# Attention turns with keys turned in place in a ring of three half-sample blocks, and a new order of work

**Profiler page.** The page is one execution under the profiler, slowest core; times in us unless marked ns, Lnnn a source line. Parts: engine busy times, 40 slices in busy tenths (PEclk is TensorE's granted clock), DMA queues, the critical chain, the costliest instruction groups (busy, mean ns, idle before and its releaser), DMA issues. The chain is left out here.

```text
span 1666.0 us, 33341 instructions
## 1 busy us (share of the span) xinstructions
PE 1411.2 (85%) x13819; PEld 943.8 (57%) x13819; DVE 619.8 (37%) x1466; ACT 366.7 (22%) x954; POOL 111.7 (7%) x187
## 2 busy tenths in 40 slices
PE   5999878788889587777748999999889769999995
PEld 3434545456556455544536766666567546676674
DVE  3225167766511310100125778877810401111112
ACT  1011244544421100000003333443310110100011
POOL 0001102322210100000020000000000000000001
PEclk9999968777879588898978999999889779999997
DMA  9367348987861589999992445555240769999983
GB/s 315 136 248 252 126 133 272 313 291 247 315 240 37 190 296 396 397 386 397 392 283 66 112 146 161 162 169 180 100 138 1 293 220 394 396 384 388 383 321 115
DMA packets 198631, 407.74 MB, mean 245 GB/s; under 512 B 14632, under 2 KB 101401, under 8 KB 198425
## 3 DMA queue, kind: packets, MB, share of 16 engines
q1 hardware_dynamic: 163760, 333.21, 55.2%
q0 software_dynamic: 14880, 48.98, 8.8%
q10 hardware_dynamic: 19836, 23.36, 4.7%
HBM read 363.86 MB, written 41.64 MB: 243 GB/s over the span
## 5 line engine op out<-in xcount | busy, mean ns | idle before, releaser
L1453 PE MATMUL four<-ring,arena 128*32 128x256 f32 x4096 | 260.7, 410 | 67.3 <-issue 65.7
L1453 PEld LDWEIGHTS four<-ring,arena 128*32 128x32 f32 x4096 | 167.2, 118 | 152.1 <-issue 100.3
L1984 PE MATMUL four<-xnT,ring 128*128 128x320 f32 x768 | 215.9, 435 | 0.0
L1984 PEld LDWEIGHTS four<-xnT,ring 128*128 128x128 f32 x768 | 142.5, 190 | 62.0 <-issue 8.0
L1473 PE MATMUL bank<-ring,arena 128*32 128x256 f32 x2560 | 144.8, 380 | 5.1 <-issue 2.7
L1576 DVE TENSOR_TENSOR arena<-arena,four 128x128 f32<-128x128 f32 x64 | 18.5, 289 | 319.5 <-ACT arena L1519 319.5
L1473 PEld LDWEIGHTS bank<-ring,arena 128*32 128x32 f32 x2560 | 96.5, 110 | 43.4 <-issue 9.6
L1519 ACT ACTIVATE arena<-four 128x128 f32<-128x128 f32 x64 | 17.8, 278 | 333.6 <-PE four L1453 333.6
L766 DVE STREAM_TRANSPOSE ring<-ring 128x1024 f32<-128x1024 f32 x64 | 76.3, 1225 | 39.3 <-PE four L866 16.1
L808 POOL DMA_DIRECT2D ring<-in_cache_v x128 | 69.1, 540 | 223.0 <-issue 210.3
L343 PE MATMUL four<-ring,xnT 128*128 128x512 f32 x160 | 72.8, 611 | 0.0
(11 more groups left out here) (406 smaller groups left out, 1923.3 us busy)
## 6 DMA issues: line engine op xcount, KB each, us to landing
ring<-in_w_expert_down SPq DMA_DIRECT2D x32, 2048.0 KB, 12.8
ring<-in_w_expert_gate SPq DMA_DIRECT2D x32, 2048.0 KB, 13.6
ring<-in_w_expert_up SPq DMA_DIRECT2D x32, 2048.0 KB, 19.2
ring<-in_cache_k SPq DMA_DIRECT2D x128, 256.0 KB, 4.5
ring<-in_cache_v POOLq DMA_DIRECT2D x128, 256.0 KB, 5.8
ring<-in_w_in_even SPq DMA_DIRECT2D x9, 2048.0 KB, 15.9
ring<-in_w_in_odd SPq DMA_DIRECT2D x16, 1024.0 KB, 9.5
ring<-in_w_in_odd SPq DMA_DIRECT2D x16, 512.0 KB, 10.6
```

What stands on the lines that cost most here:

```text
L1453: mm = pe.matmul(bank[2 + s][pair_rows(p), 0:256].rearrange("p (q n) -> p q n", q=2), x_in[par][:, k, 32 * s:32 * s + 32], w[:, :, k, P * ...
L1984: mm = pe.matmul(bank[c % 3][:, 0:NT], w[:, k, P * (c % 4):P * (c % 4) + P], xnT[:, k, 0:NT], start=(k == 0), stop=(k == KC - 1))
```

**Timings so far.**

| what | value |
|---|---|
| median of three runs | 1675.9 us (1669.13 to 1676.91) |
| profiled execution: own time, span | 1667.68 us, 1666.0 us |
| mean granted clock of TensorE | 0.891 |
| TensorE matmul / VectorE / ScalarE busy | 85% / 37% / 22% of the span |
| scores of sample 0 begin; of sample 7 | 207.2 us; 429.6 us |
| output projection begins | 478.0 us |
| DMA share, 340 to 400 us | 0.77, at 256 GB/s |

**Reference program.**

```python
k_past = pool_k[page_table[:, :n_full * ppb]].astype(F32).reshape(db, n_full, MOBA_BLOCK, nh, hd)
kbar = jnp.mean(k_past, axis=2)
gate = jnp.einsum('bthd,bnhd->bthn', qf, kbar)
_, sel = lax.top_k(gate, n_sel)
...
s_sel = jnp.einsum('bthd,bthjkd->bthjk', qf, k_sel) * scale
...
s = jnp.concatenate([s_sel.reshape(db, t, nh, n_s), s_own], axis=-1)
p = jax.nn.softmax(s, axis=-1)
o = jnp.einsum('bthjk,bthjkd->bthd', p[..., :n_s].reshape(s_sel.shape), v_sel)
```

**Modification.** Keys: slots 3, 4 and 5 become a ring of three blocks of half a sample (four units each). A unit is turned in place. Half 0 of sample b + 2 is loaded when sample b's scores are done and half 0 of sample b + 1 is turned; half 1 of b + 1 when the scores of b are done. The scores read their pages from two of the three blocks.

Prompt head: all of its products use bank 6; its mask, exponentials, turning and outputs run a turn after its scores. Retention: the first state product moves behind the scores, the sums ahead of the values, the second state product behind the second turning of probabilities. Of the output projection's weights, none is loaded ahead of the last scores.

```diff
-        k_unit = [ring[:, 3, 1024 * i:1024 * i + 1024] for i in range(4)]
-        kT = ring[:, 4:6, :].rearrange("p s n -> p (s n)")
-        kT_of = kT.rearrange("p (g c i) -> p g c i", g=N_PAGES, c=16)
+        K_BLOCKS = 3
+        k_blocks = ring[:, 3:3 + K_BLOCKS, :]
+        k_pages = k_blocks.rearrange("p s (g c i) -> p s g c i", g=8, c=16)
+        def half_block(b, half):
+            return (2 * b + half) % K_BLOCKS
+        def key_unit(b, u):
+            at = 1024 * (u % 4)
+            return k_blocks[:, half_block(b, u // 4), at:at + 1024]
+        def unit_loaded(u):
+            return ("k0_loaded", 128) if u < 4 else (f"k{u - 3}_loaded", 32)
...
-            i = UNITS * b + u
-            dve.wait_ge(sem(f"k{u % 4}_loaded"), 32 * (i // 4 + 1))
-            wait_pos(dve, "s_done", b)
-            dve.transpose(kT[:, 1024 * u:1024 * u + 1024], k_unit[u % 4]).then_inc(sem("kt_turned"), 1)
+            name, n = unit_loaded(u)
+            dve.wait_ge(sem(name), n * (b + 1))
+            dve.transpose(key_unit(b, u), key_unit(b, u)).then_inc(sem("kt_turned"), 1)
...
+            for b in range(DEC_BATCH):
+                sp.wait_ge(sem("s_done"), b + 1)
+                if b + 1 < DEC_BATCH:
+                    load(b + 1, 4, 5, 6, 7)
+                if b + 2 < DEC_BATCH:
+                    sp.wait_ge(sem("kt_turned"), UNITS * (b + 1) + 4)
+                    load(b + 2, 0, 1, 2, 3)
...
 # TensorE, one turn
                 ret.scores(b)
-                ret.states(b, 0)
                 scores(b)
                 if last:
-                    prompt.outputs(b - 1)
+                    prompt.turn(b - 1)
                 ret.outputs(b)
                 if last:
+                    prompt.outputs(b - 1)
                     turn_probs(b - 1, 0)
-                ret.states(b, 1)
+                ret.states(b, 0)
+                ret.sums(b)
                 if last:
                     values(b - 1, 0)
                     turn_probs(b - 1, 1)
-                ret.sums(b)
-                prompt.scores(b)
+                ret.states(b, 1)
                 if last:
                     values(b - 1, 1)
-                prompt.turn(b)
                 if b + 1 < DEC_BATCH:
                     own_scores(b + 1)
                 if last:
                     turn_outputs(b - 1)
+                prompt.scores(b)
...
 # VectorE, one turn
                 ret.scale(b)
                 if last:
+                    prompt.mask(b - 1)
                     ret.out(b - 1)
                 keys(b + 1, 0, 1)
+                if last:
+                    prompt.probs(b - 1)
+                keys(b + 1, 2, 3)
+                maxima(b, 0)
                 ret.update(b, 0)
-                maxima(b, 0)
-                keys(b + 1, 2)
                 maxima(b, 1)
                 ret.update(b, 1)
                 if b + 1 < HEADS:
                     ret.spread(b + 1)
                 offsets(b)
-                keys(b + 1, 3, 4)
-                prompt.mask(b)
-                keys(b + 1, 5, 6)
-                prompt.probs(b)
-                if last:
-                    normalise(b - 1)
-                keys(b + 1, 7)
+                keys(b + 1, 4, 5, 6, 7)
                 if b + 1 < DEC_BATCH:
                     own_mask(b + 1)
                 if last:
+                    normalise(b - 1)
                     outputs(b - 1)
```

More of the change, by code:

```diff
@@ L504, in scores @@
                 pe = self.pe
-                wait_pos(pe, "pm_T_taken", h)
+                wait_pos(pe, "ret_root", h)
                 b, r, j = bank[4], rows(h), h // 2
@@ L515, in states @@
                     pe.wait_ge(sem("k_spread"), h + 1)
-                    wait_pos(pe, "pm_max", h)
+                    wait_pos(pe, "pm_out", h)
                 else:
@@ L525, in outputs @@
                 pe, rv, rk = self.pe, q_tok["rv"], q_tok["rk"]
-                wait_pos(pe, "pm_out", h)
+                wait_pos(pe, "ret_out", h)
                 b, s, v, kd = bank[5], sc_sb, slice(DV * h, DV * h + DV), slice(HD * h, HD * h + HD)
@@ L672, in turn @@
                 pe.wait_ge(sem("pm_probs"), h + 1)
-                pe.wait_ge(sem("ret_root"), h + 1)
                 for i in range(3):
-                    mm = pe.transpose(bank[4][:, P * i:P * i + P], pm_s[:, P * i:P * i + P], ident[:, :])
+                    mm = pe.transpose(bank[6][:, P * i:P * i + P], pm_s[:, P * i:P * i + P], ident[:, :])
                 mm.then_inc(sem("pm_T"), 1)
@@ L680, in outputs @@
                 pe.wait_ge(sem("pm_T_taken"), h + 1)
-                pe.wait_ge(sem("ret_out"), h + 1)
-                o, v = bank[5], slice(HD * h, HD * h + HD)
+                o, v = bank[6], slice(HD * h, HD * h + HD)
                 pe.matmul(o[rows(h), 0:2 * P], mv[:, 0, v], pm_T[:, 0:2 * P], start=True, stop=False)
@@ L724, in pm_take_turned @@
             wait_pos(act, "pm_o", h)
-            own.step_to(act.copy(pm_T, bank[4][:, 0:3 * P]), sem("pm_T_taken"), h + 1)
+            own.step_to(act.copy(pm_T, bank[6][:, 0:3 * P]), sem("pm_T_taken"), h + 1)
         def pm_take_outputs(act, own, h):
             act.wait_ge(sem("pm_o"), h + 1)
-            own.step_to(act.copy(catT[rows(h), 8 + h // 2, 0:SEQ], bank[5][rows(h), 0:SEQ]), sem("pm_out"), h + 1)
+            own.step_to(act.copy(catT[rows(h), 8 + h // 2, 0:SEQ], bank[6][rows(h), 0:SEQ]), sem("pm_out"), h + 1)
         def load_consts(act):
@@ L749, in build @@
         UNITS = 8
-        k_unit = [ring[:, 3, 1024 * i:1024 * i + 1024] for i in range(4)]
         v_quarter = [ring[:, i // 2, 2048 * (i % 2):2048 * (i % 2) + 2048].rearrange("p (k n) -> p k n", k=4) for i in range(4)]
-        kT = ring[:, 4:6, :].rearrange("p s n -> p (s n)")
-        kT_of = kT.rearrange("p (g c i) -> p g c i", g=N_PAGES, c=16)
+        K_BLOCKS = 3
[8 more added lines that the diff above has]
+            return ("k0_loaded", 128) if u < 4 else (f"k{u - 3}_loaded", 32)
         probs = part(0, 2, PAST_LEN, of=ring[:, 2, :])
-        W_OUT_SLOTS = (3, 4, 5)
+        W_OUT_SLOTS = (4, 3, 5)
         def pair_rows(j):
@@ L761, in turn_keys @@
         def turn_keys(dve, b, u):
-            i = UNITS * b + u
-            dve.wait_ge(sem(f"k{u % 4}_loaded"), 32 * (i // 4 + 1))
-            wait_pos(dve, "s_done", b)
-            dve.transpose(kT[:, 1024 * u:1024 * u + 1024], k_unit[u % 4]).then_inc(sem("kt_turned"), 1)
+            name, n = unit_loaded(u)
+            dve.wait_ge(sem(name), n * (b + 1))
+            dve.transpose(key_unit(b, u), key_unit(b, u)).then_inc(sem("kt_turned"), 1)
         def first_keys_dve(dve):
             for u in range(UNITS):
-                dve.wait_ge(sem("proj_done"), 13 if u < 4 else 18)
                 turn_keys(dve, 0, u)
@@ L811, in keys_sp, with load @@
         def keys_sp(sp):
[L812 to L824, removed]
+            def load(b, *units):
+                for u in units:
+                    name, n = unit_loaded(u)
+                    page_loads(sp, "cache_k", key_unit(b, u).rearrange("p (k n) -> p k n", k=2), 2 * (UNITS * b + u), name)
+            sp.wait_ge(sem("proj_done"), 10)
+            load(0, 0, 1, 2, 3)
+            sp.wait_ge(sem("proj_done"), 13)
+            load(0, 4, 5, 6, 7)
+            sp.wait_ge(sem("turned"), 4)
+            load_state(sp, 0)
+            sp.wait_ge(sem("proj_done"), 18)
+            sp.wait_ge(sem("kt_turned"), 4)
+            load(1, 0, 1, 2, 3)
+            for b in range(DEC_BATCH):
[5 more added lines that the diff above has]
+                    load(b + 2, 0, 1, 2, 3)
+                if b % 2 == 1 and b + 1 < DEC_BATCH:
+                    store_state(sp, b // 2)
+                    load_state(sp, b // 2 + 1)
             w_out_sp(sp)
@@ L828, in w_out_sp @@
         def w_out_sp(sp):
-            for i, (s, producer, n) in enumerate(((3, "kt_turned", UNITS * DEC_BATCH), (4, "s_done", DEC_BATCH), (5, "s_done", DEC_BATCH))):
-                sp.wait_ge(sem(producer), n)
+            for i, s in enumerate(W_OUT_SLOTS):
                 sp.dma_start(slot_f[s], d["w_out_even"][0][512 * i:512 * i + 512, :].rearrange("(k p) n -> p k n", p=P))\
@@ L860, in scores @@
                 wait_pos(pe, "sm_out", b - 1)
+                lo, hi = sorted((half_block(b, 0), half_block(b, 1)))
+                pages = k_pages[:, lo:hi + 1:hi - lo]
                 for g in range(2):
@@ L866, in scores @@
                                 mm = pe.matmul(bank[a][32 * j:32 * j + 16, :], q_win[b % 2][r, 2 * j + half, 8 * g:8 * g + 16],
-                                               kT_of[r, :, 4 * j + 2 * g + half, :], start=(g == 0 and half == 0),
+                                               pages[r, :, :, 4 * j + 2 * g + half, :], start=(g == 0 and half == 0),
                                                stop=(g == 1 and half == 1))
@@ L945, in attention_pe @@
                     turn_outputs(b - 1)
-            prompt.outputs(HEADS - 1)
```

(31 more changed lines are left out.)

**Forecast.** The prediction took the attention loop as bounded by a TensorE-VectorE chain and key transfers; 16 us lost in six turns, less 6 at sample 1's scores and 4 in the tail, gave +6 us, 1682 us, range 1663 to 1700.

**After the run.** Run time went up by 1.3%.

The changed kernel took 1693.15 us in the median of four executions (1692.39 to 1700.99), where the kernel before took 1673.64 us (four executions) on the same chip. The ratio is 1.0132, with a 95% interval of 1.01 to 1.0164: slower by 1.3%. It is worked out from the single executions, so it is not quite the quotient of the medians (1.0117). The profiled execution's span went from 1666.0 to 1690.8 us.

The account below looks back on a forecast made before the run.

Parts of the forecast that it names:

- the loss per turn: Six attention turns: 34.9 us each in the new order against 32.3 before, 6 x 2.6 = 16 us lost.
- The forecast's own sum: Whole kernel: 16 us lost in turns, less 6 at sample 1's scores and 4 after the last scores, +6 us.
- the waits for keys: Six attention turns: 13.1 us of waiting for key transfers taken as gone, as keys get a whole turn to land.
- VectorE's tail: After the second state product: update 0.65, spread 0.6, offsets 2.3, four key units 4.7, mask and normalise 1.0; 9.3 us.
- VectorE from the scaling to the prompt's probabilities: Start of a turn: scale 0.6, mask 1.35, retention output 3.2, two key units 2.3, probabilities 0.7; 8.2 us.
- TensorE from there to the second state product: Middle of a turn: 12.9 us at full clock, with 2 us priced per turn for products at the slower clock.
- Output turning, prompt scores and retention scores up to the next scaling: End of a turn, after VectorE normalises: 2.5 us.
- The prediction's rival: Loop at full clock, some chain overlapping: 31.5 us turns, 15 us won, 1661 us; faster by over 0.5% had 0.27.
- late wait of TensorE for the prompt head's probabilities: Attention loop before the change: 17.6 us in all, which the prediction took as gone.
- Sample 1's scores: Start of the loop: about 6 us sooner, as sample 1's first four units are turned during sample 0's scores.
- The tail behind the last scores: After the loop's last scores: loses about 3 to 4 us, counted as 4 in the sum.
- The rival of the keys' ring: Follow-up theory, not in the prediction: the loop's time goes to the key ring's bursts, two-block scores and later weights.

**Why the prediction was right.**

**The outcome.** The forecast was 1682 us, in 1663 to 1700, slower the likeliest; measured were 1693.15 us, ratio 1.0132 (1.01 to 1.0164). The direction and its reason held; the loss per turn was set too small, 16 us in six turns where 28.6 were measured. The forecast's own sum was +6 us, with slower at 0.40 and faster at 0.27, so the number alone, inside a wide range, says little for it; the terms below say more.

**The main cause.** The change removes the waits for keys (1.7 us left in the whole execution, 13.1 us in six turns before), but its order of work makes each turn one serial ring of VectorE and TensorE. VectorE's tail (update, spread, offsets, four key units, normalise: 9.4 us) starts only when the second state product is done, and that product now stands behind the values; TensorE's output turning, and all that follows it, waits behind the four key units. TensorE waits 41.8 us in six turns for it, and the six turns went from 193.6 to 222.2 us. Two runs show it, each against the changed kernel with the retention mask issued earlier, which alone changed nothing (1693.97 us, ratio 1.0146). With the normalising put ahead of the four key units as well, the kernel took 1673.26 us (ratio 1.0024, 0.999 to 1.0058) and a turn 32.0 us. With both state products put ahead of the values instead, it took 1679.52 us (ratio 1.0065, 1.0037 to 1.0092) and a turn 34.3 us.

Of the 5.0 us a turn that the earlier normalising won against the changed kernel, the links of the ring account for one half: from the second state product to the next scaling a turn took 9.8 us, not 12.3. The other half, 2.6 us, is TensorE's own stretch, which ran the same products in 13.9 us, not 16.5, at a higher granted clock (0.78 over the six turns, not 0.75). Whether the clock rose because TensorE waited less is not shown.

**The loop, term by term.** The prediction added up a turn from durations of the kernel before, as it would run in the new order, and came to 34.9 us; measured were 37.0.
- VectorE from the scaling to the prompt's probabilities: 8.2 us forecast, 8.3 measured.
- TensorE from there to the second state product: 12.9 us at full clock and 2 us for the slower clock, 14.9 in all. Measured were 13.2 to 19.3 us, 16.5 in the mean of six turns. This is the term that was mis-sized, in both parts. Behind the scores of the last sample the same 136 products ran at a granted clock of 1.00 and took 12.0 us, so full clock costs 12.0, not 12.9, and the slower clock 4.5 us a turn, not 2.
- VectorE's tail: 9.3 us forecast, 9.4 measured.
- Output turning, prompt scores and retention scores up to the next scaling: 2.5 us forecast, 2.6 to 3.8 measured, 2.9 in the mean. With the mask issued earlier it was 2.6 in every turn, so what goes beyond that is the scaling's wait for the mask.

TensorE's stretch at full clock, behind the scores of the last sample, and the longest of the six (window, us; busy us and instructions of PE, PEld (TensorE's weight loads), DVE (VectorE), ACT (ScalarE) and POOL (GpSimd); granted clock, DMA share, GB/s):

```profile
454.07:466.02 11.95, 11.89 (x136) 9.55 (x140) 3.19 (x3) 8.42 (x27) 0.86 (x2) 1.00 1.00 382
342.10:361.38 19.28, 19.28 (x136) 15.22 (x140) 5.20 (x5) 7.40 (x21) 1.08 (x2) 0.57 0.69 204
```

In the shortest of the six stretches one values step took 1.08 us and one state product 1.08; in the longest the same steps took 1.94 and 1.97. That is TensorE at its two levels, 2.4 and 1.2 GHz, and over the six turns the granted clock was 0.75, against 0.78 before. The prediction's rival, products at full clock and a turn of 31.5 us, did not come for this reason.

The Trainium skill, in "TensorE: Matmul & The Clock Gate" (Part 1: The HAM clock gate), says that the array's clock is either full or half and nothing between; the two durations of the same step here, 1.08 and 1.94 to 1.97 us, agree.

The prediction also took the late wait of TensorE for the prompt head's probabilities (17.6 us in six turns before) as gone. It stayed, at 18.9 us; but the sum had it all the same, as VectorE's work from the scaling to the probabilities.

**The gains.** Sample 1's scores were forecast 6 us sooner, for units turned under sample 0's scores. Sample 0's turn did shrink by 6.1 us (28.8 to 22.7), and four units were turned from 203.38 to 207.99 us, under the scores; but that turn also lost VectorE's work on the prompt head's probabilities, about 2 us, so the match is in part luck. Another 4.2 us came before it, of which 2.0 is the first state product that now stands behind the scores; this was not in the sum. The tail behind the last scores was forecast 3 to 4 us shorter and became 1.4 us longer (48.4 to 49.7): TensorE waits 7.82 us there for the last sample's values, of which the last load was issued at 484.98 us, just behind a 2 MB load of expert weights (483.38 us). Whether that is the reason was not tried.

**The sum.** 28.6 - 10.3 + 1.4 is 19.7 us up to the output projection, where the forecast had 16 - 6 - 4. The profiled executions differ by 5.1 us more behind it (1188.0 us before, 1193.2 after), where the change left all but the slots of the output weights as it was. So the whole difference of the two profiled executions is 24.8 us; that 19.7 is close to the slowdown of the medians (19.5) proves nothing about the 5.1. In the profiled executions of the six variants that rest was 1192.1 to 1195.2 us in five and 1187.5 in one. It may be variation between executions, or a cost of the change that lies behind the loop; the runs leave this open.

**The rival of the keys' ring.** That the ring itself costs, by transfers in bursts or scores read from two blocks, does not explain the slowdown, since the kernel with normalising and mask early keeps the ring and has a ratio of 1.0024, whose interval (0.999 to 1.0058) holds 1. A small cost that other gains make up for is not excluded. The ring in the old order of work took 1699.93 us (ratio 1.0187): there TensorE waited 17.0 us for the retention state, whose store and load were queued behind keys, and VectorE 25.0 us for the mask. What the ring alone would bring with those two loads in time stays open.

**What to carry to other kernels.**

When a transfer wait is taken away by reordering, write down the new turn as a ring of links across engines, with each link's start tied to the end of another, and add it up; here the sum gave the sign, which the removed waits alone (13.1 us) had wrong. Work that nobody waits for until the next stage (four key units) belongs behind the short step that another engine does wait for (normalise). And a load that stands in an engine's queue behind others inherits their waits: before moving a step that frees buffers, look at what is queued behind the loads that it releases.

**What the runs showed of the hardware that was not expected.**

GpSimd issued the 256 KB page loads of values at 1.15 us each (0.54 busy and 0.61 idle), so the retention mask behind eight of them was issued 8.6 us after the first. Moving that one issue ahead took the kernel with early state products from 1719.64 us (ratio 1.0299) to 1679.52 us (ratio 1.0065), while the mask itself had needed 3.5 to 5.5 us from issue to landing. The Trainium skill, in "DMA: Bandwidth & Descriptors" (Issuing engines are not separate DMA queues), says that issuing from several engines saves only the time to initiate a DMA, "which is usually small relative to the DMA itself"; for one load the trace bears this out in part, 1.15 us against a median of 3.9 us from issue to landing. But eight initiations in a row took longer than the load that waited behind them, so in such a queue the initiations are the cost.

The same products took 12.0 us in one turn and 19.3 in another of the same kernel, at granted clocks of 1.00 and 0.57. In the kernel with the normalising early but the mask late, a turn of 30.4 us followed one of 40.3 us; the difference of 9.9 us is, to within 0.2, TensorE's stretch up to the second state product (11.9 against 19.3 us) and 2.8 us of the scaling's wait for the mask.

The single product that turns the outputs took 0.47 or 0.48 us in all six turns in which TensorE had waited about 7 us for it, 0.33 in all six with a wait of 1.2, and either after waits of 2.3 to 2.9. So an order that leaves TensorE waiting can be priced twice, by the wait and by the slower clock behind it. It is no rule for a whole turn: with the state products early, where that wait was 1.2 us, the granted clock over the six turns was 0.73, lower than the 0.75 of the changed kernel.
